# A mixed prefill and decode layer: the routing stage's second part in another order, its one-hots joined, and the first expert's loads moved into it

## The diff under test

TensorE's second part is in another order: `gate_up(2)` and `turn_h(0)` come ahead of the mask sums, `router(8)` ahead of `gate_up(1)`, and all `down`s come between the `place`s, so that `place(8)` is the stage's last work. The three VectorE instructions for each of the six choices of a tile become four for the whole tile, with broadcast operands. The plan of the blocks is written before the one-hots and not after them. ScalarE issues the loads of the first expert's weights inside the stage, into a buffer that held the output projection's weights, and GpSimd issues the gather of its rows once the list of slots is there. The expert stage no longer issues these.

```diff
@@ TensorE, routing
                 if 1 <= a <= NT + 1:
                     turn_x1(a - 1)
-                if a == NT + 1:
-                    gate_up(1)
+            gate_up(1)
+            gate_up(2)
+            turn_h(0)
             pe.wait_ge(dv, 1)
             pe.wait_ge(in_used, NT + 1)
...
             mm.then_inc(pp, 1)
-            gate_up(2)
-            turn_h(0)
             gate_up(3)
+            turn_h(1)
             down(0)
+            gate_up(4)
+            turn_h(2)
             pe.wait_ge(dv, 2)
-            pe.wait_ge(scores_ready, NT + 1)
-            nc.tensor.transpose(pR[0:1], be[:], k.ident[:]).then_inc(pp, 1)
-            turn_h(1)
-            gate_up(4)
+            pe.wait_ge(hT_ready, 3)
+            nc.tensor.transpose(pG[0:1, 0:P], be[:], k.ident[:]).then_inc(pp, 1)
             down(1)
-            turn_h(2)
             gate_up(5)
+            turn_h(3)
             down(2)
+            gate_up(6)
+            turn_h(4)
+            down(3)
             place(0)
-            turn_h(3)
-            gate_up(6)
+            gate_up(7)
+            turn_h(5)
             place(1)
+            down(4)
+            gate_up(8)
+            turn_h(6)
             place(2)
-            down(3)
+            down(5)
             place(3)
-            turn_h(4)
-            gate_up(7)
+            turn_h(7)
+            down(6)
             place(4)
             place(5)
-            down(4)
+            turn_h(8)
+            down(7)
             place(6)
-            turn_h(5)
-            gate_up(8)
+            down(8)
             place(7)
             place(8)
-            down(5)
-            for t in range(6, NT + 1):
-                turn_h(t)
-                down(t)
@@ ScalarE, routing
             for a in range(NT + 3):
+                if a == NT + 2:
+                    silu(0)
...
                 if t + 3 <= NT:
                     silu(t + 3)
+                if t == 4:
+                    act.wait_ge(plan_ready, 1)
+                    act.wait_ge(proj_done, NT + 1)
+                    rows = bass.ds(act.value_load(k.plan[0:1, 0:1], min_val=0, max_val=NE - 1) * P, P)
+                    for dst, src in ((k.first_gate, "exp_gate"), (k.first_up, "exp_up"), (k.first_down, "exp_down")):
+                        act.dma_start(dst.rearrange("p c f -> p (c f)"), d[src][rows]).then_inc(k.first_weights, 16)
@@ GpSimd, routing
+            g.wait_ge(x1_stored, 16 * (NT + 1))
+            g.wait_ge(toks_ready, 1)
+            gather_rows_of_x1(g, d, k.first_x[0], k.toks[:, 0:1], k.first_rows)
@@ VectorE, routing
             v.drain().then_inc(sums_read, 1)
+            product(2)
...
-            product(2)
+            product(3)
+            add_shared(0)
...
             for t, R in enumerate(rows_of):
                 if t >= 2:
                     v.wait_ge(placed, t - 1)
-                for c in range(TOPK):
-                    nc.vector.tensor_scalar(at_slot[t % 2][0:R, c], io128[0:R], slotf[0:R, t, c:c + 1], None, ALU.is_equal)
-                    for a, value in enumerate((tokf[0:R, t:t + 1], chosen_w[0:R, t, c:c + 1])):
-                        last = nc.vector.tensor_scalar(in_block[t % 2][0:R, c, a], io128[0:R, 0:NBLK], blkf[0:R, t, c:c + 1],
-                                                       value, ALU.is_equal, ALU.mult)
-                last.then_inc(choices_ready, 1)
-                if t in (1, 4, 6, 8):
-                    n = (1, 4, 6, 8).index(t)
-                    product(n + 5)
-                    add_shared(n + 2)
...
+                nc.vector.tensor_tensor(of[:, :, 1], numbers(NBLK), by_choice(blkf, NBLK), ALU.is_equal)
+                nc.vector.tensor_tensor(at, numbers(P), by_choice(slotf, P), ALU.is_equal)
+                v.drain()
+                nc.vector.tensor_scalar(of[:, :, 0], of[:, :, 1], tokf[0:R, t:t + 1], None, ALU.mult)
+                v.drain()
+                nc.vector.tensor_tensor(of[:, :, 1], of[:, :, 1], by_choice(chosen_w, NBLK), ALU.mult)
+                v.drain().then_inc(choices_ready, 1)
+                if t == 0:
+                    add_shared(3)
+                    product(6)
+                if t == 2:
+                    product(7)
+                if t in (3, 4, 5, 7):
+                    add_shared((3, 4, 5, 7).index(t) + 4)
+                if t == 3:
+                    product(8)
+            add_shared(8)
             v.wait_ge(placed, NT + 1)
...
             nc.vector.tensor_tensor(k.toks[:, 0:NBLK], vacant[:], pG[:, 0:NBLK], ALU.add)
-            for t in range(6, NT + 1):
-                add_shared(t)
+            v.drain().then_inc(toks_ready, 1)
@@ experts
-            load_gate_up(0, 0)
-            load_down(0, 0)
             load_gate_up(1, 1)
...
-            gather(k.toks[:, 0:1], 0)
-            gather(k.toks[:, 1:2], 1)
...
-            turn(0, 0, 0)
+            turn(0, 0, 0, first=True)
+            pe.wait_ge(k.first_weights, 48)
```

More of the change, by code:

```diff
@@ L518, in alloc_room @@
     k.w1_loaded, k.w_out_loaded = (ctx.enter_context(nc.semaphore(n)) for n in ("w1_loaded", "w_out_loaded"))
+    k.first_weights, k.first_rows = (ctx.enter_context(nc.semaphore(n)) for n in ("first_expert_loaded", "first_rows_gathered"))
+    of_expert = 2 * D
+    k.first_gate, k.first_up = (room[:, n * of_expert:(n + 1) * of_expert].rearrange("p (c f) -> p c f", c=DC) for n in range(2))
+    k.first_down = room[:, 2 * of_expert:3 * of_expert].rearrange("p (c n) -> p c n", c=2)
+    k.first_x = [room[:, 3 * of_expert + u * D:3 * of_expert + (u + 1) * D] for u in range(2)]
 def ssd(nc, k, d):
@@ L2099, in route @@
         pRH, pG = ps("r_pRH", [P, 512]), ps("r_pG", [P, 512])
-        pR, pH = pRH[:, 0:P], pD[:, 0, 0:2 * P]
+        pR, pH = pRH[:, 0:P], pRH[:, P:3 * P]
         consts, mix_loaded, xr_loaded, mix_in_psum, mixT_ready, proj_done, in_used = (
@@ L2110, in route @@
         acc_stored = [sem(f"acc_stored{u}") for u in range(2)]
+        plan_ready, toks_ready = sem("plan_ready"), sem("toks_ready")
         block = ctx.enter_context(nc.Block())
@@ L2166, in _ @@
             inv_std(NT, NS)
+            g.wait_ge(proj_done, NT + 1)
+            for u in range(2):
+                g.memset(k.first_x[u], 0.0)
+            g.drain()
+            g.wait_ge(x1_stored, 16 * (NT + 1))
+            g.wait_ge(toks_ready, 1)
+            gather_rows_of_x1(g, d, k.first_x[0], k.toks[:, 0:1], k.first_rows)
         @block.tensor
@@ L2234, in turn_h @@
                 else:
-                    pe.wait_ge(sums_read, 1)
+                    pe.wait_ge(scores_ready, NT + 1)
                 for c in range(2):
@@ L2244, in down @@
                     pe.wait_ge(acc_ready, t)
+                else:
+                    pe.wait_ge(sums_read, 1)
                 if t == NT:
@@ L2364, in _ @@
                     turned(xT[:, a - 1], pD, rows_of[a - 1], x1T_ready)
-            for t in range(3):
-                silu(t)
+            silu(1)
+            silu(2)
             for t in range(NT + 1):
@@ L2495, in _ @@
             for a in range(NT + 3):
+                if a == NT + 2:
+                    product(0)
                 if a >= 2:
@@ L2500, in _ @@
             v.drain().then_inc(dv, 1)
-            product(0)
             product(1)
@@ L2544, in _ @@
                 v.drain()
+                if t == 2:
+                    product(4)
                 if t == 4:
[L2546 to L2549, removed]
+                    add_shared(1)
+                if t == 6:
+                    product(5)
+            add_shared(2)
             nc.vector.tensor_scalar(blkf[:], dstf[:], 1.0 / P, (P - 1) / (2.0 * P), ALU.mult, ALU.subtract)
@@ L2557, in _ @@
             v.drain()
-            for t, R in enumerate(rows_of):
-                if t >= 2:
-                    v.wait_ge(placed, t - 1)
-                for c in range(TOPK):
-                    nc.vector.tensor_scalar(at_slot[t % 2][0:R, c], io128[0:R], slotf[0:R, t, c:c + 1], None, ALU.is_equal)
-                    for a, value in enumerate((tokf[0:R, t:t + 1], chosen_w[0:R, t, c:c + 1])):
-                        last = nc.vector.tensor_scalar(in_block[t % 2][0:R, c, a], io128[0:R, 0:NBLK], blkf[0:R, t, c:c + 1],
-                                                       value, ALU.is_equal, ALU.mult)
-                last.then_inc(choices_ready, 1)
-                if t in (1, 4, 6, 8):
-                    n = (1, 4, 6, 8).index(t)
-                    product(n + 5)
-                    add_shared(n + 2)
             v.wait_ge(pp, 2)
-            nc.vector.tensor_copy(k.plan[:, 0:NBLK], pR[0:1, 0:NBLK])
+            nc.vector.tensor_copy(k.plan[:, 0:NBLK], pG[0:1, 0:NBLK])
             nc.vector.tensor_copy(k.plan[:, P - 1:P], incl[0:1, NE - 1:NE])
@@ L2582, in _, with by_choice, numbers @@
             v.memset(k.toks[:, NBLK:P], 0)
+            v.drain().then_inc(plan_ready, 1)
+            for t, R in enumerate(rows_of):
+                if t >= 2:
```

(44 more changed lines are left out.)

## The program it belongs to

```python
def moe_ffn(h, router_w, router_bias, w_gate, w_up, w_down, sh_gate, sh_up, sh_down):
    scores = jax.nn.sigmoid(jnp.dot(h, router_w, preferred_element_type=jnp.float32))
    ...
    _, idx = lax.top_k(jnp.where(keep, biased, NEG), TOP_K)
    w = jnp.take_along_axis(scores, idx, axis=1)
    w = w / jnp.sum(w, -1, keepdims=True) * ROUTED_SCALE
    ...
    dest = pad_start[e_sorted] + jnp.arange(nk) - start[e_sorted]
    slot_tok = jnp.full((cap,), n, jnp.int32).at[dest].set(tok_sorted).reshape(n_blocks, MOE_BLOCK)
    slot_w = jnp.zeros((cap,), jnp.float32).at[dest].set(w_sorted).reshape(n_blocks, MOE_BLOCK)
    block_e = jnp.minimum(jnp.searchsorted(pad_end, jnp.arange(n_blocks) * MOE_BLOCK, side='right'), N_EXPERTS - 1)

    def expert_block(i, acc):
        tok = slot_tok[i]
        e = block_e[i]
        y = swiglu(h_pad[tok], w_gate[e], w_up[e], w_down[e])
        return acc.at[tok].add(y.astype(jnp.float32) * slot_w[i][:, None])

    acc = lax.fori_loop(0, n_blocks, expert_block, jnp.zeros((n + 1, d), jnp.float32))
    return (acc[:n] + swiglu(h, sh_gate, sh_up, sh_down).astype(jnp.float32)).astype(h.dtype)
```

## Baseline

| what | value |
|---|---|
| time, median of 3 | 2266.26 us |
| the profiled execution's own time | 2266.06 us |
| its span | 2264.3 us |
| PE busy in the span | 2078.6 us (92%) |
| mean granted TensorE clock | 0.947 |
| window 1300 to 1320 us | PE busy 11.13 of 20 us, granted clock 0.74 |
| window 1320 to 1380 us | PE busy 60 of 60 us, granted clock 1.00 |
| window 1400 to 1420 us | PE busy 16.12 of 20 us, granted clock 0.83 |
| window 1420 to 1440 us | PE busy 4.94 of 20 us, granted clock 0.72 |
| window 1440 to 1460 us | PE busy 13.46 of 20 us, granted clock 0.69 |
| gather of expert rows (`e_x`), issue to landing | median 9.2 us for the first three |
| load of an expert's gate, up, down | medians 6.8, 8.8, 7.9 us over the stage |

### Profiler output for the unedited kernel

The page is one execution under the profiler, slowest core; times in us unless marked ns, Lnnn a source line. Parts: engine busy times, 40 slices in busy tenths (PEclk is TensorE's granted clock), DMA queues, the critical chain, the costliest instruction groups (busy, mean ns, idle before and its releaser), DMA issues. The chain is left out here.

```text
span 2264.3 us, 37577 instructions
## 1 busy us (share of the span) xinstructions
PE 2078.6 (92%) x11843; PEld 1514.9 (67%) x11843; DVE 787.5 (35%) x2156; ACT 468.9 (21%) x1071; POOL 344.9 (15%) x400
## 2 busy tenths in 40 slices
PE   7999997999999699997599888699999999999996
PEld 5667664879999456775345435477777777777772
DVE  3443443660000356663346776211111111111114
ACT  1111112330000166661211000011111111111113
POOL 0000000113320021111000000122222222222212
PEclk9999998999999589997799999799999999999997
DMA  7101103659884800005142000599999999999996
GB/s 266 53 30 37 53 24 117 172 176 312 286 283 129 200 11 11 7 11 224 54 143 92 30 19 29 228 344 349 360 352 349 359 362 358 349 353 357 355 319 195
DMA packets 185277, 439.18 MB, mean 194 GB/s; under 512 B 49837, under 2 KB 121462, under 8 KB 158746
## 3 DMA queue, kind: packets, MB, share of 16 engines
q1 hardware_dynamic: 133426, 330.63, 39.6%
q0 software_dynamic: 25248, 83.06, 14.2%
q10 hardware_dynamic: 26496, 24.13, 3.3%
HBM read 383.02 MB, written 69.78 MB: 200 GB/s over the span
## 5 line engine op out<-in xcount | busy, mean ns | idle before, releaser
L2793 PE MATMUL e_pG<-e_gate,e_xT 128*128 128x256 f32 x1072 | 244.8, 382 | 1.1 <-ACT e_xT L2846 1.1
L2793 PE MATMUL e_pG<-e_up,e_xT 128*128 128x256 f32 x1072 | 242.3, 379 | 0.0
L2807 PE MATMUL e_pY<-e_down,e_hT 128*128 128x512 f32 x536 | 241.2, 593 | 0.5 <-ACT e_hT L2863 0.5
L2793 PEld LDWEIGHTS e_pG<-e_up,e_xT 128*128 128x128 f32 x1072 | 203.7, 190 | 27.7
L1119 PE MATMUL ph<-arena,weight_room 128*128 128x128 f32 x1920 | 219.1, 277 | 0.9 <-DMA arena<-i_cache_kv_cmp 0.9
L1119 PEld LDWEIGHTS ph<-arena,weight_room 128*128 128x128 f32 x1920 | 217.6, 194 | 1.6 <-DMA arena<-i_cache_kv_cmp 1.0
L2793 PEld LDWEIGHTS e_pG<-e_gate,e_xT 128*128 128x128 f32 x1072 | 200.5, 192 | 26.5 <-ACT e_xT L2846 1.6
L2736 POOL DMA_INDIRECT s_acc<-e_y,add_rows x67 | 106.0, 1583 | 572.8 <-ACT e_y L2880 567.1
L2922 DVE TENSOR_TENSOR e_h<-e_silu,e_pG 128x256 f32<-128x256 f32 x67 | 28.2, 421 | 436.1 <-ACT e_silu L2859 436.1
L2807 PEld LDWEIGHTS e_pY<-e_down,e_hT 128*128 128x128 f32 x536 | 96.8, 190 | 96.9 <-issue 96.8
L2196 PE MATMUL r_pO<-weight_room,mixT 128*128 128x512 f32 x256 | 114.3, 605 | 2.4 <-ACTq L2329 2.4
(11 more groups left out here) (572 smaller groups left out, 2796.3 us busy)
## 6 DMA issues: line engine op xcount, KB each, us to landing
e_gate<-i_exp_gate SPq DMA_DIRECT2D x67, 1024.0 KB, 6.8
e_up<-i_exp_up SPq DMA_DIRECT2D x67, 1024.0 KB, 8.8
e_down<-i_exp_down SPq DMA_DIRECT2D x67, 1024.0 KB, 7.9
arena<-i_cache_kv_cmp SPq DMA_DIRECT2D x216, 128.0 KB, 4.9
arena<-i_cache_kv_cmp ACTq DMA_DIRECT2D x184, 128.0 KB, 6.6
arena<-i_cache_kv_cmp POOLq DMA_DIRECT2D x112, 128.0 KB, 5.7
arena<-i_w_in SPq DMA_DIRECT2D x3, 2048.0 KB, 16.1
weight_room<-i_x SPq DMA_DIRECT2D x8, 512.0 KB
```

Source lines behind the costliest of these rows:

```text
L2793: mm = nc.tensor.matmul(pG[u][:, at:at + FE], xT[u][:, c], w[u][:, c], start=(c == 0), stop=(c == DC - 1))
L2807: mm = nc.tensor.matmul(pY[u][:, h], hT[u][:, f], wd[u][:, f, h * 512:(h + 1) * 512], start=(f == 0), stop=(f == 1))
```

## On the chip

The edit saved 1.5% of the run time.

The changed kernel takes 2232.82 us, median of 4 runs (2229.53 to 2236.1), against 2267.36 us (2265.95 to 2269.4, 4 runs): a ratio of 0.985, 95% interval 0.9825 to 0.9875, or 34.5 us less. The profiled executions have spans of 2264.3 and 2227.7 us, 36.6 us apart.

The account below looks back on a forecast made before the run. TensorE was taken to set the pace, so only its waits, slow clock and the handover could be saved: 22 us in the routing stage plus 8 us at the handover, 30 us, giving 2236 us, range 2227 to 2246 us.

Parts of the forecast that it names:

- TensorE sets the pace, so only its waits and its slow clock can be saved: Routing stage: TensorE, busy throughout 1320 to 1380 us, computes the same; it should end near 1405 us, not 1427: 22 us.
- The clock's term: TensorE in the routing stage: removing half-speed stretches was to save about 4 us.
- Filling the first gap is worth its 8.9 us: Before the mask sums: gate_up(2) fills TensorE's 8.87 us idle wait for the last tile's choice, removing 8.9 us.
- The joined one-hots win little: VectorE, routing stage: four whole-tile operations take 3.8 us a tile with drains, against 4.2 us, so little is won.
- The estimate of 3.8 us a tile: VectorE's one-hots: four operations of 672 or 768 elements, about 0.86 to 0.96 us each, 3.8 us with drains.
- The additions, spread between one-hots, no longer queue at the end: End of the routing stage: some 5 us of TensorE's waits for VectorE's additions go away.
- The danger named: Rival: VectorE and TensorE wait on each other, some 3 us at nine tiles, near 2275 us; slower held at 0.02.
- The handover takes 9 to 12 us instead of 18, so 6 to 9 us are saved: TensorE's last routing work to first transposition of expert rows: early list, gather and weights cut 18.0 us to 9 to 12.
- The stage's end overlaps the gather: Handover to the experts: the gather follows the list at once and the stage's end runs beside it; no separate size given.
- The expert blocks do not change: Expert stage: its blocks are bound by TensorE and keep their time; no saving expected.

## Looking back

### Why the prediction was right

The prediction was 2236 us within 2227 to 2246 us, that is 30 us saved; 2232.82 us and 34.5 us were measured. The interval of the measured ratio, 0.9825 to 0.9875, stands for 28 to 40 us, so the times alone do not tell 30 us from 34.5. **The main cause is the order of the shared expert's work around the routing's waits on TensorE: with the order alone, with the old one-hots and the old late loads, the kernel took 2238.49 us (ratio 0.9872, interval 0.9826 to 0.9918) and kept 27.3 of the 33.2 us that the traces show for the stage and the handover.** In that order shared-expert matmuls of other tiles stand where TensorE used to wait for VectorE. Of the 27.3 us, 21.8 lie in the stage up to TensorE's last work; the other 5.4 lie in the handover to the experts and are in part due to memsets that also moved (below). In the full change TensorE's idle time, from the turn of the last x1 tile to its last routing work, fell from 18.6 to 1.3 us, and the same 415 matmuls took 6.7 us less at a higher granted clock (0.97 against 0.91).

- *TensorE sets the pace, so only its waits and its slow clock can be saved.* Right. The sum was 22 us: 8.9 us of waiting for the last tile's choice, 4.5 for one-hots and some 5 for additions, and 4 us of half-speed work. The traces give 24.0 us: 17.3 us of idle time and 6.7 us of busy time, which is the clock. The clock's term was too small. The Trainium skill, "TensorE: Matmul & The Clock Gate", section "What's actually happening", says that the throttled state is the default and activity releases it. The trace agrees: before, the granted clock was 0.74 in the 20 us that held the 8.87 us wait (1300 to 1320 us) and 1.00 from 1320 to 1400 us; it was still 1.00 during the 4.49 us wait and fell behind it, to 0.72 from 1401 to 1413 us. After, it was 1.00 from 1300 to 1400 us.
- *Filling the first gap is worth its 8.9 us.* So it stands in the sum, but it holds only together with the rest: in the kernel before, with `gate_up(2)` and the turn of the first hidden tile alone moved ahead of the mask sums, the trace shows 3.7 us saved, as a `down` then waited 3.86 us for an addition. The times of that kernel show no saving that is clear of noise (ratio 0.9988, interval 0.9967 to 1.0009).
- *The joined one-hots win little.* Right. In the kernel before they saved nothing that can be seen (2265.84 us, ratio 0.9998, interval 0.9979 to 1.0018). Without them the changed kernel needs 0.8 us more by the trace, and 2.5 us more where the first expert's loads are late; in both TensorE waits 1.8 us more. The estimate of 3.8 us a tile was too high: 3.44 us. The three operations on two tensors took 0.86 us (672 elements, two of them) and 0.95 us (768), as estimated, but the product with one value per partition took 0.57 us for the same 672 elements. The Trainium skill, "VectorE: DVE Perf Modes", section "The perf-mode tier table (the rule you actually need)", puts `tensor_scalar` on 32-bit operands in SBUF in the 2x mode and `tensor_tensor` in the 1x mode. The trace agrees in direction, 569 ns against 858 ns.
- *The additions, spread between one-hots, no longer queue at the end.* Right: TensorE's waits for them, 4.0 and 1.2 us in sum, are gone. The danger named, that VectorE and TensorE would wait on each other at each tile, did not come: VectorE waited 4.6 us for places, TensorE 0.3 us for one-hots.
- *The handover takes 9 to 12 us instead of 18, so 6 to 9 us are saved.* 8.81 us, 9.2 us saved: just past the expected size, but the reason held only in part, so the size is partly luck. I gave it to the early loads with the stage's end beside them. With every first load put back to the expert stage the handover took 13.0 us, so 5.0 us were saved without them: 2.8 us where memsets left the head of the expert stage, which the prediction left out, 1.2 us by the shorter tail of VectorE, and 1.1 us whose cause stays open. The early gather gave 4.3 us (13.15 us with it alone put back). The early weights saved nothing that lasts, by the traces: with the gather late, they spared a wait of 1.6 us before the first expert's matmuls, but from the first transposition of expert rows to the end both kernels took the same (820.0 us with early weights, 819.9 without).
- *The stage's end overlaps the gather.* This step failed. The next stage began 6.8 us after VectorE's last work with the gather issued inside the stage, and 2.3 us after it with the gather alone issued outside: the stage's end did not run beside the gather but came some 4.5 us later for it. What the early issue won was that the gather ran beside no other transfer and landed in 4.3 us, where it otherwise landed in 8.9 us.
- *The expert blocks do not change.* Right: from the first transposition of expert rows to the end 818.9 us before and 819.2 after.

Beyond these, 3.7 us of the profiled spans' difference lie ahead of the reordered part, and ahead of the whole routing stage, which starts on TensorE at 1126.12 us before and 1122.35 us after. The turn of the last x1 tile starts between 1285.00 and 1295.95 us in the traces of all these kernels, without following the edits; so the 3.7 us are taken for a difference between executions and not for the change's work. What makes it stays open.

### What to carry to other kernels

Where one engine is the bottleneck, list its waits, ask what independent work already stands behind each in its own stream, and move it ahead; then look again, since a gap that is filled alone only brings forward the next wait (3.7 us of 8.9 came through in the trace). Work that another engine must do to free a single buffer belongs as early in that engine's stream as its input allows, not behind a batch. A faster instruction sequence on an engine that has slack is worth little (9.4 us less work on VectorE gave 0.8 to 2.5 us), and a load issued ahead of a stage's end may hold that end up, so compare when the next stage starts and not only when the load lands.

### What the runs showed of the hardware

- A gather issued by GpSimd just before the end of a stage delayed the start of the next one for all engines: 6.8 us after VectorE's last work against 2.3 us with the gather alone issued in the next stage. It landed near 1406.8 us and the next stage began at 1408.4 us. That the end waits for exactly the landing is only argued from these two times.
- The same gather landed 4.3 us after its issue with no other transfer beside it, and 8.7 to 9.2 us after it when two to five expert weight loads and the next block's gather were issued around it. Which of these slows it was not tested.
- The clock can take back what a shorter wait gives: in the trace with 0.9 us less waiting before the last places, a later `down` ran 5.24 us at a granted clock of 0.73 to 0.78 instead of 3.67 us at 1.00, and the distance did not shrink. The wait right ahead of it was 2.77 us in both traces, so the same wait was followed by a slow clock in one and by the full clock in the other.
